# Input loads of a decoder block: x with its columns as one load, the residual turned out of x on TensorE, two units laid contiguously

**Profile.** How to read it: one execution, slowest core, us unless ns; L and a number is a source line. 1 busy time by engine, 2 the same in 40 slices (tenths; PEclk the granted TensorE clock), 3 DMA queues, 4 the chain that set the end, 5 groups by cost and what they waited for, 6 DMA issues and landing times.

```text
span 193.9 us, 2082 instructions; the slowest of 8 cores (191.3 to 193.9 us)
## 1 busy us (share of the span) xinstructions
PE 101.4 (52%) x810; PEld 51.0 (26%) x810; DVE 86.3 (44%) x213; ACT 39.2 (20%) x70; POOL 46.7 (24%) x43
## 2 busy tenths in 40 slices
PE   0069999999987455683435200765133330333062
PEld 0058998853442211221112100221001110111021
DVE  1275807000236200693532798984443533453551
ACT  2357237021520401005005004010000000000031
POOL 1000441300000000080434233232534432538000
PEclk9999999999999955555555555555555555555555
DMA  4999999999999999999999999999999999999930
GB/s 118 289 311 320 368 319 362 326 341 340 333 345 346 340 313 302 334 346 328 331 338 353 335 346 348 351 308 351 331 362 343 348 314 326 338 350 329 303 132 27
DMA packets 9570, 61.31 MB, mean 316 GB/s; under 512 B 1204, under 2 KB 1460, under 8 KB 2776
## 3 DMA queue, kind: packets, MB, share of 16 engines
q0 software_dynamic: 4896, 33.56, 50.7%
q1 hardware_dynamic: 4520, 27.60, 42.8%
q10 hardware_dynamic: 144, 0.01, 0.1%
HBM read 61.04 MB, written 0.13 MB: 315 GB/s over the span
## 4 chain that ended last, share of the span: by engine, by line
DMA 66%; PE 24%; issue 3%; DVE 3%; ACT 1%; POOL 1%; SPq 0%; POOLq 0%; DVEq 0%
DMA ring<-in_experts,expert 42%; DMA ring<-in_stream 19%; DMA ring<-in_experts,late_rows 5%; PE psum L684 4%; PE psum L699 3%; PE psum L758 2%; PE psum L739 2%; PE psum L741 2%; PE psum L740 2%; PE psum L708 1%; PE psum L709 1%; PE psum L707 1%; DVE ring L637 1%; POOL ring L334 1%; PE psum L728 1%
## 5 line engine op out<-in xcount | busy, mean ns | idle before, releaser
L684 PE MATMUL psum<-ring,spread 128*32 128x256 f32 x256 | 31.0, 634 | 61.9 <-DVE spread L644 61.9
L324 POOL DMA_INDIRECT ring<-in_experts,expert x30 | 34.7, 1157 | 101.7 <-DVE expert L609 46.7
L637 DVE SCALAR_TENSOR_TENSOR ring<-ring,x_wide 128x1024 f32<-128x1024 f32 x32 | 38.9, 1225 | 33.8 <-DMA ring<-in_experts,expert 33.4
L684 PEld LDWEIGHTS psum<-ring,spread 128*32 128x32 f32 x256 | 9.5, 158 | 82.8 <-DVE spread L644 75.4
L436 ACT ACTIVATE gelu<-dots,stats 128x2 f32<-128x2 f32 x16 | 4.7, 296 | 76.7 <-DVE ring L637 76.7
L684 PE MATMUL psum<-ring,ffn_T 128*32 128x256 f32 x128 | 14.2, 572 | 11.0 <-DMA ring<-in_stream 10.6
L257 POOL TENSOR_TENSOR lo<-ring,hi 128x1024 fp32r<-128x1024 f32 x3 | 7.2, 2394 | 27.4 <-ACT hi L358 27.4
L699 PE MATMUL psum<-h_T,ring 128*128 128x256 f32 x16 | 6.7, 607 | 11.5 <-DMA ring<-in_stream 11.5
L570 DVE MAX8 top<-psum 128x8 f32<-128x128 f32 x4 | 1.0, 290 | 18.5 <-PE psum L836 18.5
L684 PEld LDWEIGHTS psum<-ring,ffn_T 128*32 128x32 f32 x128 | 4.0, 141 | 19.7 <-DMA ring<-in_stream 16.4
L358 ACT ACTIVATE hi<-ring 128x1024 fp32r<-128x1024 f32 x7 | 7.4, 1057 | 7.3 <-PE psum L709 4.1
(11 more groups left out here) (155 smaller groups left out, 137.9 us busy)
## 6 DMA issues: line engine op xcount, KB each, us to landing
ring<-in_stream SPq DMA_DIRECT2D x23, 1024.0 KB, 23.0
x_T<-in_all_T SPq DMA_DIRECT2D x2, 512.0 KB, 6.8
squares_keys<-in_keys SPq DMA_DIRECT2D x2, 512.0 KB, 16.5
ring<-in_stream SPq DMA_DIRECT2D x2, 512.0 KB, 23.2
ring<-in_experts,expert POOLq DMA_INDIRECT x30, 11.5
x_own<-in_residual SPq DMA_DIRECT2D x1, 128.0 KB, 29.2
out_x<-x_att SPq DMA_DIRECT2D x1, 128.0 KB, 1.7
mask<-in_hidden SPq DMA_DIRECT2D x1, 64.0 KB, 15.0
```

What stands on the lines that cost most here:

```text
L324: pool.indirect_dma_start(ring[:, 2 * home(g):2 * home(g) + 2, :].rearrange("p a d -> p (a d)"), None, experts, bass.IndirectOffsetOnAxis( ...
L637: dve.scalar_tensor_tensor(down_of(g), down_of(g), 1.0, x_wide[:, :, :].rearrange("p c n -> p (c n)"), ALU.mult, ALU.mult, accum_out=dots[ ...
L684: done = pe.matmul(target[c * OWN:(c + 1) * OWN, :], left, rows[:, c * QUARTER:(c + 1) * QUARTER], start=start, stop=stop)
```

**Starting point.**

| | before |
| --- | --- |
| median of 3 runs | 196.16 us |
| the profiled execution's own time | 195.74 us |
| its span, slowest of 8 cores | 193.9 us (191.3 to 193.9) |
| busy: PE / DVE / ACT / POOL | 101.4 / 86.3 / 39.2 / 46.7 us |
| moved by DMA | 61.31 MB, 316 GB/s over the span |
| software queue (gathers) | 33.56 MB, 50.7% of 16 engines' span |
| SyncE's hardware queue | 27.60 MB, 42.8% of 16 engines' span |
| chain that ended last | DMA 66%, PE 24%, issue 3%, DVE 3% |

**Task.**

```python
h = rmsnorm(x, norm_mix_g)
B, C, hc, q, k, v = split(h @ w_in)                 # 1024 -> 6 x 512
y_conv = B * causal_dwconv3(C * hc)
y_attn = causal_attention(q, k, v)                  # 8 heads x 64
x = x + concat(rmsnorm(y_conv), rmsnorm(y_attn)) @ w_out
xn = rmsnorm(x, norm_ffn_g)
s1, s2 = sub-key scores of xn @ peer_w_query        # per head, 128 each
g, eidx = softmax/indices of the top 16 of s1 + s2
x = x + sum_k g_k * gelu(expert_down[eidx_k] . xn) * expert_up[eidx_k]
out = rmsnorm(x, final_norm_g)
```

**Patch.** x and the columns become one input of 128 rows of 8,304 bytes, read by one load into `x_cols`. The loads of the columns and of the residual are gone. Behind the gain matmuls and ahead of the V units, TensorE takes the core's own columns of x against the identity in 8 matmuls (32 weight columns, 128 moving columns each), into PSUM bank 0; ScalarE copies the result to `x_own` ahead of the split of unit 6; TensorE waits for that copy before unit 8, which writes the same bank. Units 38 and 39 keep their loads, but each lies in 512 KB of consecutive memory, where before the two alternated every 4 KB.

```diff
--- before.py
+++ after.py
@@ -18,6 +18,7 @@
 GROUPS = P // OWN
 ROUNDS = PH // GROUPS
 QUARTER = D // GROUPS
+COLUMNS = 2 * KC + 3 * HC
 EPS = 1e-6
 NEG = -1e30
 LOWEST = -3.4e38
@@ -56,7 +57,7 @@
     return (UNITS // 2 + g) % HOMES
 
 
-def block_kernel(nc, all_T, residual, stream, keys, columns, hidden, gains, experts, out):
+def block_kernel(nc, all_T, stream, keys, hidden, gains, experts, out):
     f32, f32r, u32, i32 = mybir.dt.float32, mybir.dt.float32r, mybir.dt.uint32, mybir.dt.int32
     ALU, ACT, AX = mybir.AluOpType, mybir.ActivationFunctionType, mybir.AxisListType
     ctx = ExitStack()
@@ -70,7 +71,9 @@
 
         ring = sb("ring", [P, RING, D])
 
-        x_T = sb("x_T", [P, KC, T])
+        x_cols = sb("x_cols", [P, KC * T + COLUMNS])
+        x_T = x_cols[:, 0:KC * T].rearrange("p (k t) -> p k t", t=T)
+        cols = x_cols[:, KC * T:KC * T + COLUMNS]
         h_T = sb("h_T", [P, KC, T])
         h_hi = sb("h_hi", [P, KC, T], f32r)
         h_lo = sb("h_lo", [P, KC, T], f32r)
@@ -86,7 +89,6 @@
         near2_sum = sb("near2_sum", [P, 2, NEAR])
         roots = sb("roots", [P, SUMS])
         rstds = sb("rstds", [P, SUMS])
-        cols = sb("cols", [P, 28])
         distance = sb("distance", [P, P], i32)
         distance_in_group = sb("distance_in_group", [P, P], i32)
         iota = sb("iota", [P, TOPK], i32)
@@ -175,6 +177,7 @@
         v_ps = psum[:, 3:5, :]
         sums_ps = bank(7, 0, SUMS)
         gain_ps = bank(6, 0, 2, QUARTER)
+        own_ps = bank(0, 0, QUARTER)
         qb_ps, qb_T_ps = bank(0, 0, QUARTER), bank(6, 0, 2, GROUPS, OWN)
         ch_ps, ch_T_ps = bank(5, 0, HALF_D), bank(7, 0, HC, 2, NEAR)
         att_ps, probs_T_ps, heads_ps = bank(1, 0, 2, T), bank(2, 0, 4, P), bank(0, 0, HC, OWN)
@@ -190,10 +193,9 @@
         gathered = [sem(f"gathered{s}") for s in range(HOMES)]
         late_down = [sem(f"late_down{s}") for s in range(LATE)]
         late_up = [sem(f"late_up{s}") for s in range(LATE)]
-        x_loaded = [sem(f"x_loaded{h}") for h in range(2)]
         keys_loaded = [sem(f"keys_loaded{r}") for r in range(ROUNDS)]
-        cols_loaded, mask_loaded, gains_loaded, residual_loaded, out_stored = map(
-            sem, ("cols_loaded", "mask_loaded", "gains_loaded", "residual_loaded", "out_stored"))
+        x_loaded, mask_loaded, gains_loaded, own_turned, own_ready, out_stored = map(
+            sem, ("x_loaded", "mask_loaded", "gains_loaded", "own_turned", "own_ready", "out_stored"))
         unit_used, memsets_done, iota_ready, consts_ready = map(
             sem, ("unit_used", "memsets_done", "iota_ready", "consts_ready"))
         gains_spread, gains_ready = map(sem, ("gains_spread", "gains_ready"))
@@ -268,13 +270,11 @@
             def load_singles():
 
                 for i in range(2):
-                    sp.dma_start(ring[:, (SINGLES + i) % RING, :], stream[SINGLES // 2][:, i * D:(i + 1) * D]
+                    sp.dma_start(ring[:, (SINGLES + i) % RING, :],
+                                 stream[SINGLES // 2].rearrange("(u a) (b d) -> u (a b) d", u=2, b=2)[i]
                                  ).then_inc(single_loaded[i], 16)
 
-            for half in range(2):
-                ks = slice(half * KC // 2, (half + 1) * KC // 2)
-                sp.dma_start(x_T[:, ks, :], all_T[half].rearrange("p (k t) -> p k t", t=T)
-                             ).then_inc(x_loaded[half], 16)
+            sp.dma_start(x_cols[:, :], all_T).then_inc(x_loaded, 16)
             for n in range(0, UNITS, 2):
                 if n >= RING:
 
@@ -286,8 +286,6 @@
                 if n == V0:
                     sp.dma_start(gains_sb[:, :], gains).then_inc(gains_loaded, 16)
                     sp.dma_start(mask[:, :, :], hidden.rearrange("p (b t) -> p b t", t=T)).then_inc(mask_loaded, 16)
-                if n == CH0:
-                    sp.dma_start(x_own[:, :], residual).then_inc(residual_loaded, 16)
                 if n in (CONV0, UNITS - 4):
 
                     sp.wait_ge(x_summed, 1)
@@ -343,11 +341,8 @@
         @block.scalar
         def _(act):
             act.preload_act_table(ACT.Sqrt)
-            act.dma_start(cols[:, :], columns).then_inc(cols_loaded, 16)
-
-            act.wait_ge(cols_loaded, 16)
+            act.wait_ge(x_loaded, 16)
             for k in range(1, KC, 2):
-                act.wait_ge(x_loaded[k // (KC // 2)], 16)
                 act.activation(h_T[:, k, :], x_T[:, k, :], ACT.Copy, scale=g_mix[:, k:k + 1]).then_inc(h_by_act, 1)
 
             def high(n):
@@ -375,6 +370,8 @@
 
             act.wait_ge(gains_spread, 1)
             act.activation(gain_wide[:, :, :], gain_ps, ACT.Copy).then_inc(gains_ready, 1)
+            act.wait_ge(own_turned, 1)
+            act.activation(x_own[:, :], own_ps, ACT.Copy).then_inc(own_ready, 1)
             for n in range(V0 + 2, QB0):
                 high(n)
             act.wait_ge(rstds_ready, 1)
@@ -473,9 +470,8 @@
             link(dve.tensor_scalar(distance_in_group[:, :], distance[:, :], OWN - 1, None, ALU.bitwise_and))
             dve.tensor_scalar(same, distance_in_group[:, :], 0.0, None, ALU.is_equal).then_inc(consts_ready, 1)
 
-            dve.wait_ge(cols_loaded, 16)
+            dve.wait_ge(x_loaded, 16)
             for k in range(0, KC, 2):
-                dve.wait_ge(x_loaded[k // (KC // 2)], 16)
                 dve.tensor_scalar(h_T[:, k, :], x_T[:, k, :], g_mix[:, k:k + 1], None, ALU.mult).then_inc(h_by_dve, 1)
             for half in range(2):
                 ks = slice(half * KC // 2, (half + 1) * KC // 2)
@@ -542,7 +538,7 @@
 
             dve.wait_ge(mix_rooted, 2)
             link(dve.reciprocal(rstd_mix, root_mix))
-            dve.wait_ge(residual_loaded, 16)
+            dve.wait_ge(own_ready, 1)
             dve.wait_ge(unit_used, CONV0)
             link(dve.scalar_tensor_tensor(x_att[:, :], out_ps[1], rstd_mix[:, 1:2], x_own[:, :], ALU.mult, ALU.add))
             dve.wait_ge(unit_used, WQ0)
@@ -730,6 +726,12 @@
             done.then_inc(gains_spread, 1)
 
 
+            for k in range(KC):
+                c, part = k // 2, slice(k % 2 * P, k % 2 * P + P)
+                done = pe.matmul(own_ps[c * OWN:(c + 1) * OWN, part], x_T[:, k, HALO:HALO + OWN], ident, start=True, stop=True)
+            done.then_inc(own_turned, 1)
+
+
             for n in range(V0, QB0):
                 wait_split(n)
                 for i in range(2):
@@ -743,6 +745,7 @@
                 done.then_inc(unit_used, 1)
 
 
+            pe.wait_ge(own_ready, 1)
             for n in range(QB0, CH0):
                 wait_unit(pe, n)
                 k = n - QB0
@@ -897,7 +900,9 @@
         [k_units, v_units]
         + [np.concatenate(pair, axis=1).reshape(KC, P, D) for pair in ((q_w, b_w), (c_w, h_w))]
         + [w_out[HALF_D:].reshape(HC, P, D), w_out[:HALF_D].reshape(HC, P, D), wq.reshape(ROUNDS * KC, P, D)])
+    singles = stream[SINGLES:SINGLES + 2].reshape(P, 2 * D)
     stream = np.ascontiguousarray(stream.reshape(UNITS // 2, 2, P, D).transpose(0, 2, 1, 3)).reshape(UNITS // 2, P, 2 * D)
+    stream[SINGLES // 2] = singles
     keys = np.stack([np.asarray(peer_sub_keys1)[0], np.asarray(peer_sub_keys2)[0]], axis=1)[heads]
     keys = np.ascontiguousarray(
         keys.transpose(3, 0, 1, 2).reshape(P, ROUNDS, 2 * GROUPS * NKEYS).transpose(1, 0, 2))
@@ -911,19 +916,17 @@
         axis=1))
 
     def feature_major(rows):
-        halves = rows.T.reshape(2, KC // 2, P, len(rows)).transpose(0, 2, 1, 3)
-        return np.ascontiguousarray(halves.reshape(2, P, -1))
+        features = rows.T.reshape(KC, P, len(rows)).transpose(1, 0, 2).reshape(P, -1)
+        return np.ascontiguousarray(np.concatenate([features, columns], axis=1))
 
     n = np.arange(P)
-    def quarters_by_group(rows):
-        return np.ascontiguousarray(rows.reshape(OWN, GROUPS, QUARTER).transpose(1, 0, 2).reshape(P, QUARTER))
 
 
     group_of = (n[None, :] // OWN == np.arange(GROUPS)[:, None]).astype(np.float32)
     gains = np.concatenate(
         [group_of] + [np.asarray(g).reshape(GROUPS, QUARTER) for g in (norm_ffn_g[0], final_norm_g)], axis=1)
     shared = {
-        "stream": stream, "keys": keys, "columns": columns, "gains": gains,
+        "stream": stream, "keys": keys, "gains": gains,
         "experts": np.concatenate([np.asarray(peer_down)[0], np.asarray(peer_up)[0]], axis=1),
     }
     in_maps = []
@@ -937,8 +940,8 @@
         hidden = (order[None, :] > own[:, None]) | (order[None, :] < 0)
         mask = np.tile(np.where(hidden, NEG, 0.0).astype(np.float32), (1, 2))
         in_maps.append({
-            "all_T": feature_major(rows), "residual": quarters_by_group(x[own]), "hidden": mask, **shared})
-    names = ["all_T", "residual", "stream", "keys", "columns", "hidden", "gains", "experts"]
+            "all_T": feature_major(rows), "hidden": mask, **shared})
+    names = ["all_T", "stream", "keys", "hidden", "gains", "experts"]
     nc = bacc.Bacc("TRN2", target_bir_lowering=False, num_devices=CORES)
```

**After the run.** Change in run time: -0.71%.

The changed kernel took 194.9 us, the median of 7 runs (194.26 to 195.31), beside 196.16 us before (7 runs). The ratio is 0.9929 with a 95% interval of 0.9909 to 0.9948, so 1.4 us less (1.0 to 1.8). The forecast was 195.5 us, 0.7 us less.

A forecast was written before the change was run, and what follows sets the result against it. The prediction took transfers to bound the kernel and summed 0.39 us (residual), 0.2 us (columns' queue) and 0.1 us (earlier first stream load) to about 0.7 us less: 195.5 us, range 194.6 to 196.4 us.

The forecast's parts named there:

- Transfers bound the kernel.: From 11.5 us until the last gathers the DMA engines have almost no free time; gather stage 340 GB/s at share 0.99.
- 128 KB of residual fewer is 0.39 us.: Removing the residual's load saves 0.131 MB at 340 GB/s, 0.39 us of a full engine set.
- One load of x and the columns saves 0.3 us.: In the head: about 0.2 us for the columns' queue removed, 0.1 us for the first stream load issued before 1.65 us.
- The contiguous single units move the same bytes, and I count nothing for them.: Loads of the single units: laying them contiguously moves the same bytes, so nothing was counted.
- TensorE's added work costs nothing at the end.: 8 small matmuls cost TensorE 0.45 to 2.1 us in front of a backlog of loads: nothing at the end.
- the forecast's strongest counter-case: Ring slots freed later by TensorE delay the stream: 2.1 us added, 0.4 saved, 197.9 us; slower by over 0.3%: chance 0.12.
- The term set to zero: The contiguous layout of the single units, for which the forecast counted nothing because the bytes are the same.
- the forecast's other terms, 0.7 us: Residual's bytes 0.39 us, the columns' queue 0.2 us and the earlier first stream load 0.1 us.

**Why the prediction was right in direction and too small in size.**

**The main cause.** The DMA engines bound this kernel: their share is 0.98 or more in nearly every stretch from 11.5 us up to the last gathers, so what shortens the transfers shortens the run. The measured 1.4 us (1.0 to 1.8) is a sum of small parts, of which two are shown. First, it reads less: with only the residual's 128 KB load replaced by a turn on TensorE, the kernel took 0.9976 of the time before (0.9962 to 0.9991), 0.5 us less. Second, it reads the same bytes from a better layout: with only the two single units (38 and 39, a load of 512 KB each) put in consecutive memory, where they had alternated every 4 KB, the kernel took 0.998 of the time (0.9965 to 0.9995), 0.4 us less, with 9570 packets and 61.31 MB as before. The one load of x and columns alone gave 0.9985 (0.9967 to 1.0002), 0.3 us by its middle, not shown by itself. The three make 0.9941, and the whole change measured 0.9929 (0.9909 to 0.9948).

**"Transfers bound the kernel."** Right. A megabyte of consecutive memory read for nobody in the stream stage added 3.4 us to the changed kernel, give or take 0.7 us, where 1.05 MB at 340 GB/s is 3.1 us.

**"128 KB of residual fewer is 0.39 us."** Right: with that load alone replaced it was 0.47 us by the middle of the ratio, with 0.39 inside the interval.

**"One load of x and the columns saves 0.3 us."** With this part alone changed the middle is 0.3 us, but the interval reaches from 0.65 us less to no gain. The forecast counted 0.1 us of it for a first stream load issued sooner. It was issued sooner, at 1.18 us instead of 1.65, but the first matmul, which waits for it, started at 10.4 to 12.1 us on the eight cores and before at 10.2 to 12.6, with a mean of 11.3 us in both: the earlier issue isn't seen there. That x now arrives whole does no harm in the profile: on the slowest cores h (x times its gains) starts at 8.8 us instead of 7.0, and the first matmul still waits for the first stream load.

**"The contiguous single units move the same bytes, and I count nothing for them."** This is the step that failed. Bytes and packets are indeed the same, but a packet's duration isn't fixed by its size. While the units alternated every 4 KB, a load of one of them read every other 4 KB of a megabyte, and its packets took 230 ns on average; with this part alone changed, from consecutive memory, the packets of the same 4 KB took 182 ns. Three kernels with alternating units had 229 to 231 ns, three with contiguous ones 182 to 197. From 66 to 72 us, in which most of these packets are read, the cores moved 299 to 325 GB/s before and 329 to 343 with this part alone changed. That difference comes to 0.41 us, and the packets' own times to 0.77 us, beside a measured 0.4 us (0.1 to 0.7). A sign of it stood in the profile before: from 66 to 72 us the share was 0.99 at only 320 GB/s on the slowest core, below the 340 of the gather stage at the same share. A full engine set at a lower rate is a reason to look at the layout of what is read.

**"TensorE's added work costs nothing at the end."** Right within what the runs can tell, and the forecast's strongest counter-case, that ring slots freed later would delay the stream, fell. One turn held TensorE for 1.03 us, at a granted clock of 0.50. Done six times it held it for 2.83 us at full clock, and the kernel's ratio was 0.9942 (0.9921 to 0.9963), the changed kernel's within the interval. Beside the kernel before, which had the same full clock, TensorE was then 2.5 us late at unit 8 on average over the cores, and the kernel was faster all the same. Beside the changed kernel it was not late at all, as that one ran the stage from 29 to 44 us at 0.80 to 0.93. The loads show where a late TensorE goes: on the slowest core of the changed kernel the two single units were issued 4.4 us later than before (54.61 instead of 50.20 us) and landed after 18.7 us instead of 23.2, so at the same time.

**The size.** The forecast was 0.7 us less and 1.4 us was measured (1.0 to 1.8). The term set to zero, the layout of the single units, was worth 0.4 us. The three parts by their middles make 1.2 us; the last 0.2 us is within the intervals and has no cause shown. That the forecast's other terms, 0.7 us, meet the 0.8 us that the two other parts gave is partly luck, as the 0.3 us of the one load isn't shown. The time itself, 194.9 us, lies in the range given, 194.6 to 196.4 us.

**A known case that is near.** The Trainium skill, page "DMA: Bandwidth & Descriptors", section "Latency and other measured facts", says that copies between tensors in HBM slow down when the rows of a tile lie a large power of two apart, from 207 GB/s at a pitch of 512 KiB to 103 at 4 MiB, and that a padded pitch or contiguous tiles avoid it; the mechanism is marked there as an inference. Runs here agree in direction, for loads from HBM at a pitch of only 8 KB with rows of 4 KB: packets of 230 ns beside 182 ns for the single units. Whether it is the same mechanism was not tested.

**What stays open.** The loss by layout isn't one figure. The single units are both halves of a megabyte, read as two loads issued right behind each other, and lost 0.4 us. A megabyte added to the changed kernel as two loads, each of one unit of a pair with the other left unread, cost 5.7 us where the same amount from consecutive memory cost 3.4. Its own packets were slow (235 ns on average, beside 184 ns), but about 1.7 us of the 2.3 us were lost from 46 to 52 us, when no packet of it was in flight and the ordinary stream loads moved 246 to 264 GB/s instead of 347 to 359. Whether the cause is the unread half, the simultaneous loads of eight cores, or the neighbours in the queue was not tried.

**What to carry to other kernels.**

Where the DMA share is 0.98 or more and the chain passes through loads, price a change by what it does to the transfers: bytes at the stage's rate, and also the layout, since a load that reads alternate 4 KB pieces moved slower here with the same packets. Look for stretches in which the share is full but GB/s is low, and try what one load reads in consecutive memory. Look up which packets are in such a stretch before you name its cause. A small input that is another one in a different order can be turned on an engine that stands ahead of a backlog: here 1 us of TensorE, which cost nothing measurable, bought 0.5 us of the end.

**What the hardware did that was not expected.**

A 4 KB packet of a single unit took 182 to 197 ns on average from consecutive memory (three kernels) and 229 to 231 ns from alternate pieces (three kernels), with the DMA engines full in both.

With a megabyte of alternate pieces added, the cores moved 257 to 304 GB/s from 36 to 42 us, while its packets were in flight, and then 246 to 264 GB/s from 46 to 52 us, when they had all landed, at a share of 0.94 to 0.99. There 8 KB packets of ordinary loads took 502 ns on average, and 373 ns with the same megabyte from consecutive memory. The first of the added packets, from 34 to 36 us, were not slow: 159 to 166 ns on the eight cores. Neither that nor the slow stretch behind the loads is explained.

TensorE's granted clock between 29 and 44 us was 1.00 on all cores in the profile before and with six turns, and 0.80 to 0.96 in those of the whole change and of each part alone, one of which (the single units) has the same TensorE instructions as the kernel before. These are one profiled execution each. The times don't follow it: the kernel before, at full clock, is by its middle the slowest of the six.
